# Retrieval of experts by quarters of 32 slots, with separate rings for the gathered u and v rows

## The diff under test

A retrieval now has 4 quarters of 2 heads (32 slots), each in 5 parts; `s_idx` counts quarters, and gathers of a quarter begin when it is there. Ahead of the loop only quarter 0 of tile 0 and one part of quarter 1 are retrieved; the rest of tile 0 hangs behind steps 1 to 16. The 8 buffers become two rings, `v_ring` in the lower half and `u_ring` in the upper half of the same memory. What lay in the upper half goes elsewhere (`hT`, `subk_b`, `qpT`, `SC_0`), and the first gather waits for the projection of tiles 0 and 1 (`s_mo` 2) and for its quarter; the wait for PE's queries and scores (`s_qf`, `s_sf` 8) stands at step 6. Two steps of v are gathered at steps 6 and 7, the others from step 10 on as before. The mixing pieces of tiles 2 and 3 begin at step 14 in place of step 6, their tail is packed from step 42 on, and the sample's compression begins at step 60 in place of 56. One buffer holds the two halves of `w1` in turn where there were two.

```diff
-        pq = Place(half_at)
-        pq.take(1024)
-        hT = [arena[:, k:k + 1024].rearrange("p (c s) -> p c s", c=KC) for k in (mid + 3072, front + 3072)]
-        subk_b = pq.take(2048).rearrange("p (g k) -> p g k", g=16)
-        qpT = pq.take(2048).rearrange("p (g s) -> p g s", g=16)
-        SC_0 = pq.take(2048).rearrange("p (g k) -> p g k", g=16)
+        hT = [arena[:, k:k + 1024].rearrange("p (c s) -> p c s", c=KC) for k in (kept, front + 3072)]
+        subk_b = [mix_p[:, 2 * D:2 * D + 512], mix_p[:, 3 * D:3 * D + 512], mix_p[:, D + 512:2 * D], tmpo_p]
+        subk_b = [a.rearrange("p (g k) -> p g k", g=4) for a in subk_b]
+        qpT = arena[:, tail_at - D:ring_at].rearrange("p (g s) -> p g s", g=16)
+        SC_0 = arena[:, mid + 3072:mid + 5120].rearrange("p (g k) -> p g k", g=16)
...
-        uv = [p6.take(2 * D) for _ in range(NR)]
+        v_ring = [p6.take(D) for _ in range(NR)]
+        u_ring = [p6.take(D) for _ in range(NR)]
...
+        def v_at(h):
+
+            if h in (V_FIRST, V_FIRST + 1):
+                return h - V_FIRST
+            return h - LAG_V if h >= LAG_V + 2 else None
...
-        PER_R, PER_RS = 16, 7
-        U_ALONE = 6
-        AFTER = [U_ALONE + k for k in range(K0)]
-        AFTER += [56 + 2 * st + (0, 0, 1)[k] for st in range(DB) for k in range(3)]
-        AFTER += [72 + 2 * st + (0, 0, 1)[k] for st in range(DB) for k in range(3)]
+        R_FRONT = [(0, 0, k) for k in range(4)] + [(0, 1, 0)]
+        R_SEQ = [(0, 1, 1), (0, 1, 2), (0, 1, 3), (0, 0, 4), (0, 1, 4)]
+        R_SEQ += [(t, q, k) for t in range(PT) for q in range(4) if (t, q) > (0, 1) for k in range(5)]
+        R_SEQ += [(PT, 0, k) for k in range(5)]
+
+        AFTER = [14 + k for k in range(K_MIX)]
+        AFTER += [42, 42, 43, 43, 44, 45, 46, 46, 47, 47, 48]
+        AFTER += [48 + k for k in range(K0 - K_MIX - 11)]
+        AFTER += [60 + 7 * st // 4 + (0, 0, 1)[k] for st in range(DB) for k in range(3)]
+        AFTER += [75 + 7 * st // 4 + (0, 0, 1)[k] for st in range(DB) for k in range(3)]
...
-        R_AFTER = [U_ALONE + 2 + 4 * k // 3 for k in range(PER_R)]
-        R_AFTER += [49, 50, 51, 52, 53, 54, 54, 55, 55, 56, 56, 57, 58, 59, 60, 61]
-        R_AFTER += [62, 62, 63, 64, 65, 65, 66, 67, 68, 69, 70, 70, 71, 72, 73, 73]
-        R_AFTER += [120, 120, 121, 121, 122, 122, 123]
+        R_AFTER = [1, 2, 4, 6, 7] + [8, 9, 10, 11, 12] + [12, 13, 14, 15, 16]
+        R_AFTER += [n + k for n in (17, 24, 31, 38) for k in range(5)]
+        R_AFTER += [52, 53, 54, 55, 56, 57, 58, 59, 60, 60, 61, 62, 63, 64, 65, 65, 66, 67, 68, 69]
+        R_AFTER += [70, 71, 72, 73, 74, 74, 75, 76, 77, 78, 78, 79, 80, 81, 82, 83, 84, 85, 86, 87]
+        R_AFTER += [120, 120, 121, 122, 123]
+        V_FIRST = 6
...
-            sp.dma_start(W1_s[0], i["w1"][0].rearrange("p (k n) -> p k n", k=16)).then_inc(s_w1, 16)
-            sp.wait_ge(s_tk, PT)
-            sp.dma_start(W1_s[1], i["w1"][1].rearrange("p (k n) -> p k n", k=16)).then_inc(s_w1, 16)
-
-            sp.wait_ge(s_hp, 2 * len(CSTEPS))
+            sp.dma_start(W1_s, i["w1"][0].rearrange("p (k n) -> p k n", k=16)).then_inc(s_w1, 16)
+            sp.wait_ge(s_hp, 2 * (NC_P + DB))
+            sp.dma_start(W1_s, i["w1"][1].rearrange("p (k n) -> p k n", k=16)).then_inc(s_w1, 16)
+
+            sp.wait_ge(s_hp, 2 * len(CSTEPS))
+            sp.wait_ge(s_tk, PT)
+            sp.wait_ge(s_dot, r_step(PT - 1, 3, 4) + 3)
...
-            pool.wait_ge(s_cpv, 2)
-            for z in range(2):
-                nc.gpsimd.memset(spread_w[z], 0.0).then_inc(s_sz, 1)
-            pool.wait_ge(s_qf, 8)
-            pool.wait_ge(s_idx, 1)
-            load_u(0)
-            for h in range(N_STEP - 1):
-                if h == 0:
+            pool.wait_ge(s_mo, 2)
+            for h in range(-1, N_STEP - 1):
+                if h + 1 < N_HALL:
+                    if (h + 1) % 8 == 0:
+                        pool.wait_ge(s_idx, (h + 1) // 8 + 1)
+                    load_u(h + 1)
+                if h == V_FIRST:
+                    pool.wait_ge(s_qf, 8)
                     pool.wait_ge(s_sf, 8)
-                if h + 1 < N_HALL:
-                    if h + 1 in H0:
-                        pool.wait_ge(s_idx, H0.index(h + 1) + 1)
-                    load_u(h + 1)
-                if h >= LAG_V:
-                    load_v(h - LAG_V)
+                    for z in range(2):
+                        nc.gpsimd.memset(spread_w[z], 0.0).then_inc(s_sz, 1)
+                if v_at(h) is not None:
+                    load_v(v_at(h))
```

More of the change, by code:

```diff
@@ L419, in program @@
         slot_a = ps.take(2048)
-        VCm = ps.take(DB * 128).rearrange("p (b c) -> p b c", b=DB)
+        WV_f = ps.take(DB * 128)
         slot_b = ps.take(2048)
@@ L429, in program @@
         PTs = arena[:, pts_at:pts_at + 17 * P].rearrange("p (k r) -> p k r", k=17)
-        W1_s = [arena[:, mid + 4096 * v:mid + 4096 * v + 4096].rearrange("p (k n) -> p k n", k=16) for v in range(2)]
-        pa = Place(mid, mid + 2 * 16 * 256)
+        W1_s = arena[:, mid:mid + 4096].rearrange("p (k n) -> p k n", k=16)
+        VCm = arena[:, mid + 4096:mid + 5120].rearrange("p (b c) -> p b c", b=DB)
+        pa = Place(mid, mid + 4096)
         Sslc = pa.take(PAST + NS)
@@ L437, in program @@
         g4 = pa.take(248)
+        g3f = pa.take(24)
+        pa = Place(mid + 5120, mid + 8192)
         OE = pa.take(512)
-        g3f = pa.take(24)
         KTw = pa.take(512)
         WK = [pa.take(512) for _ in range(2)]
-        WV = [pa.take(512) for _ in range(4)]
+        WV = [pa.take(512) for _ in range(2)] + [WV_f[:, 0:512], WV_f[:, 512:1024]]
         wq_s = [w_half(front), w_half(mid)]
@@ L617, in program, with r_step @@
         AFTER += [111 + k for k in (0, 2, 2, 3, 4, 5, 6, 7, 8, 8)]
-        R_AFTER = [U_ALONE + 2 + 4 * k // 3 for k in range(PER_R)]
-        R_AFTER += [49, 50, 51, 52, 53, 54, 54, 55, 55, 56, 56, 57, 58, 59, 60, 61]
-        R_AFTER += [62, 62, 63, 64, 65, 65, 66, 67, 68, 69, 70, 70, 71, 72, 73, 73]
-        R_AFTER += [120, 120, 121, 121, 122, 122, 123]
+        R_AFTER = [1, 2, 4, 6, 7] + [8, 9, 10, 11, 12] + [12, 13, 14, 15, 16]
[4 more added lines that the diff above has]
+        V_FIRST = 6
         assert len(AFTER) == N_PIECES and AFTER == sorted(AFTER) and AFTER[-1] < N_HP - 1
-        assert len(R_AFTER) == (PT - 1) * PER_R + PER_RS and R_AFTER == sorted(R_AFTER)
-        assert all(R_AFTER[PER_R * t - 1] < H0[t] - 1 for t in range(1, PT)) and R_AFTER[-1] < N_HP - 1
+        assert len(R_AFTER) == len(R_SEQ) and R_AFTER == sorted(R_AFTER)
+        assert all(R_AFTER[R_SEQ.index((t, q, 3))] < H0[t] + 8 * q - 1 for t, q, k in R_SEQ if k == 3)
+        def r_step(t, q, k):
+            return R_AFTER[R_SEQ.index((t, q, k))]
         USES = {NC_P + st: K0 + PER_STEP * st for st in range(NC_S)}
@@ L636, in retrievals_at @@
         def retrievals_at(h):
-            return [k for k in range(len(R_AFTER)) if R_AFTER[k] == h]
+            return [R_SEQ[k] for k in range(len(R_AFTER)) if R_AFTER[k] == h]
         NORMS = [("in", 0), ("in", 1)]
@@ L704, in rest_sync @@
             sp.wait_ge(s_mo, 2)
-            sp.dma_start(subk_b, i["subk"]).then_inc(s_sk, 16)
+            for k in range(4):
+                sp.dma_start(subk_b[k], i["subk"][:, 4 * k:4 * k + 4]).then_inc(s_sk, 16)
             for q4, done in ((2, 1), (3, 2), (1, 5), (0, 6)):
@@ L710, in rest_sync @@
             sp.wait_ge(s_cou, PT)
-            sp.wait_ge(s_idx, 2)
+            sp.wait_ge(s_tk, 2)
             load_w_out(wout_l)
@@ L778, in load_chunk @@
                 if last is None and SLOT[n] == 0:
-                    pool.wait_ge(s_idx, PT)
+                    pool.wait_ge(s_idx, 4 * PT)
                 elif last is None:
@@ L795, in rest_gpsimd @@
                 else:
-                    h = (R_AFTER[3 * PER_R - 1] + 2, AFTER[K0 - 2] + 2, AFTER[K0 - 2] + 2)[SLOT[n]]
+                    h = (r_step(PT - 1, 3, 3) + 2, AFTER[K0 - 2] + 2, AFTER[K0 - 2] + 2)[SLOT[n]]
                 assert h < AFTER[used], (n, h, AFTER[used])
@@ L806, in load_u @@
                 for r in range(4):
-                    nc.gpsimd.indirect_dma_start(uv[buf(h, r)][:, 0:D], None, half_rows,
+                    nc.gpsimd.indirect_dma_start(u_ring[buf(h, r)], None, half_rows,
                                                  bass.IndirectOffsetOnAxis(eidx_u[:, t % 2, s0 + r:s0 + r + 1], 0))\
@@ L1073, in rest_tensor @@
                     fl = fill8(x_sb[:, 1, :], P)
-                    pe_eng.wait_ge(s_sk, 16)
+                    pe_eng.wait_ge(s_sk, 64)
                 if nq >= 1:
@@ L1081, in rest_tensor @@
                         g = 4 * q4 + j
-                        last = mm(PB[2 + (nq - 1) % 4][:, j * P:(j + 1) * P], qpT[:, g, :], subk_b[:, g, :])
+                        last = mm(PB[2 + (nq - 1) % 4][:, j * P:(j + 1) * P], qpT[:, g, :], subk_b[q4][:, j, :])
                     last.then_inc(s_sf, 1)
@@ L1170, in front_pieces @@
```

(101 more changed lines are left out.)

5 lines of the change are left out of this document (2 added, 3 removed).

## What the kernel has to compute

```python
def block_tail(x, mix, w_out, ln_g, ln_b, w_pq, sub_keys, u_tab, v_tab):
    h = layer_norm(ALPHA * x + mix @ w_out, ln_g[0], ln_b[0])
    return layer_norm(ALPHA * h + peer_ffn(h, w_pq, sub_keys, u_tab, v_tab), ln_g[1], ln_b[1])

def peer_ffn(x, w_pq, sub_keys, u_tab, v_tab):   # per block of 128 tokens
        q = (xb @ w_pq).reshape(PEER_BLOCK, PEER_HEADS, 2, PEER_QDIM // 2)
        s = jnp.einsum('phcd,hckd->phck', q, sub_keys).astype(jnp.float32)
        ts, ti = lax.top_k(s, PEER_TOPK)
        cand = ts[:, :, 0, :, None] + ts[:, :, 1, None, :]
        cidx = ti[:, :, 0, :, None] * N_KEYS + ti[:, :, 1, None, :]
        fs, fpos = lax.top_k(cand.reshape(PEER_BLOCK, PEER_HEADS, -1), PEER_TOPK)
        eidx = jnp.take_along_axis(cidx.reshape(PEER_BLOCK, PEER_HEADS, -1), fpos, axis=-1)
        g = jax.nn.softmax(fs, axis=-1)
        u = u_tab[eidx]
        v = v_tab[eidx]
        a = jax.nn.gelu(jnp.einsum('pd,phkd->phk', xb, u).astype(jnp.float32), approximate=False)
        return jnp.einsum('phk,phkd->pd', (g * a).astype(v.dtype), v)
```

## Baseline

| What | Value |
|---|---|
| Time, median of 3 runs | 2168.47 us (2164.18 to 2172.65) |
| Profiled execution: its own time, its span | 2173.1 us, 2171.3 us |
| Busy PE, DVE, ACT, POOL | 1517.5, 1230.9, 344.9, 1185.3 us |
| DMA over the span | 698.17 MB, mean 322 GB/s |
| First and last gather of u issued | 504.4 us, 2093.5 us |
| Gathers of u and of v (L807, L822) | 544 and 544, 1056 and 1043 ns mean |

### One profiled run, no edit

One profiled execution on the slowest core, in us unless ns is written; L12 is line 12 of the kernel. 1 busy time (PEld: TensorE's weight loads), 2 busy tenths in 40 slices (PEclk: granted clock), 3 DMA queues, 4 the chain that ended last, 5 costly groups with the idle time before them and its releaser, 6 DMA issues.

```text
span 2171.3 us, 21050 instructions
## 1 busy us (share of the span) xinstructions
PE 1517.5 (70%) x7484; PEld 885.2 (41%) x7484; DVE 1230.9 (57%) x2892; ACT 344.9 (16%) x748; POOL 1185.3 (55%) x1132
## 2 busy tenths in 40 slices
PE   7999998990565754747749887899575672753344
PEld 6544766690332321215527665676242241110000
DVE  3532772287887884564578669444455463538431
ACT  1221333110220310010011211111230320010000
POOL 0000000005777777776777777577577676657774
PEclk9999856895576765878969998899787786885556
DMA  4212771246999989999999999799999999999997
GB/s 143 78 63 78 46 275 68 112 155 217 345 405 391 381 321 399 409 403 401 397 412 337 390 412 410 306 410 410 369 409 411 410 396 416 413 407 391 410 371 286
DMA packets 203974, 698.17 MB, mean 322 GB/s; under 512 B 38176, under 2 KB 52192, under 8 KB 195360
## 3 DMA queue, kind: packets, MB, share of 16 engines
q0 software_dynamic: 161504, 604.58, 71.4%
q1 hardware_dynamic: 42368, 92.27, 13.0%
HBM read 690.38 MB, written 10.55 MB: 323 GB/s over the span
## 4 chain that ended last, share of the span: by engine, by line
POOL 34%; PE 25%; DMA 16%; issue 12%; DVE 11%; ACT 1%; SPq 1%; POOLq 0%; DVEq 0%; ACTq 0%
POOL arena L822 18%; POOL arena L807 15%; PE bank L852 14%; DMA arena<-in_uv,arena 12%; PE bank L2187 8%; PE bank L864 2%; DVE arena L2095 2%; DMA arena<-in_w_pq 2%; DVE arena L1830 1%; POOL arena L786 1%; DVE arena L1827 1%; DMA arena<-in_kwin 1%; SPq L2162 1%; DVE arena L1882 1%; DVE arena L1883 1%
## 5 line engine op out<-in xcount | busy, mean ns | idle before, releaser
L852 PE MATMUL bank<-arena 128*32 128x512 f32 (+11 forms) x5682 | 1121.2, 540 | 416.6 <-DMA arena<-in_uv,arena 329.1
L2095 DVE CUSTOM_DVE_ANT_0 arena<-arena 128x1024 f32<-128x1024 f32 x544 | 659.0, 1226 | 595.3 <-DMA arena<-in_uv,arena 584.5
L852 PEld LDWEIGHTS bank<-arena 128*128 128x128 f32 (+3 forms) x5682 | 623.3, 169 | 873.7 <-issue 705.9
L807 POOL DMA_INDIRECT arena<-in_uv,arena x544 | 574.7, 1056 | 287.3 <-issue 164.1
L822 POOL DMA_INDIRECT arena<-in_uv,arena x544 | 567.2, 1043 | 284.5 <-issue 154.7
L864 PE MATMUL bank<-arena 128*128 128x128 f32 (+2 forms) x736 | 142.6, 341 | 199.2 <-ACT arena L1526 104.2
L2187 PE MATMUL bank<-arena 128*128 128x272 f32 (+7 forms) x960 | 257.1, 458 | 18.0 <-DMA arena<-in_xT 7.7
L864 PEld LDWEIGHTS bank<-arena 128*128 128x128 f32 (+2 forms) x736 | 101.8, 176 | 262.0 <-ACT arena L1526 112.0
L2187 PEld LDWEIGHTS bank<-arena 128*128 128x128 f32 (+2 forms) x960 | 154.0, 189 | 117.4 <-issue 85.2
L772 POOL DMA_DIRECT2D arena<-out_p_kc x2 | 1.4, 688 | 318.6 <-DMA out_s_C<-arena 318.6
L1382 ACT ACTIVATE arena<-bank 128x512 f32<-128x512 f32 (+6 forms) x230 | 113.4, 521 | 326.7 <-PE bank L864 239.0
(11 more groups left out here) (251 smaller groups left out, 699.6 us busy)
## 6 DMA issues: line engine op xcount, KB each, us to landing
arena<-in_w_pq SPq DMA_DIRECT2D x10, 2048.0 KB, 10.4
arena<-in_uv,arena POOLq DMA_INDIRECT x1088, 9.9
arena<-in_w_out SPq DMA_DIRECT2D x6, 2048.0 KB, 11.2
arena<-in_w_in SPq DMA_DIRECT2D x5, 2048.0 KB, 7.7
arena<-in_w SPq DMA_DIRECT2D x4, 2048.0 KB, 12.5
arena<-in_w_pq SPq DMA_DIRECT2D x8, 1024.0 KB, 19.0
arena<-in_subk SPq DMA_DIRECT2D x3, 1024.0 KB, 9.3
arena<-in_xT SPq DMA_DIRECT2D x2, 1088.0 KB, 7.5
```

The costliest lines, as they stand in the source:

```text
L807: nc.gpsimd.indirect_dma_start(uv[buf(h, r)][:, 0:D], None, half_rows, bass.IndirectOffsetOnAxis(eidx_u[:, t % 2, s0 + r:s0 + r + 1], 0))\
L852: return te.matmul(out, l, r, start=start, stop=stop)
L2095: last = ve.tensor_tensor_reduce(out=uv[b][:, 0:D], in0=uv[b][:, 0:D], in1=x_sb[:, t, :], scale=1.0, scalar=0.0, op0=ALU.mult, op1=ALU.add ...
```

## Forecast, written ahead of the run

The prediction took full DMA engines, mostly carrying 1088 unchanged gathers, as the bound from 590 to 2100 us. A lead of about 55 us less 10 us for denser pieces gave 2168 - 45 = 2123 us, range 2095 to 2158 us.

## Timing with the edit

The kernel now needs 0.68% more time.

The changed kernel takes 2181.92 us (median of 8 runs, 2176.26 to 2188.42), the kernel before in the same comparison 2167.6 us: ratio 1.0068, 95% interval 1.0050 to 1.0086. It is slower by about 14 us, where 45 us less were forecast.

The account below looks back on a forecast made before the run.

Parts of the forecast that it names:

- The start: Before the loop: retrieving only the first quarter lets gathers begin at about 459 us, 45 us earlier than 504.4 us.
- a lead would pass through to the end: From 590 to 2100 us: DMA engines are full at 394 GB/s, so the gather stream's beginning and early feeding set the end.
- The lead after the start: By 590 us: 81 gathers issued against about 38 before, 43 more, worth about 55 us.
- limited by VectorE at 9.3 us each: Some ten steps after the first gather: dot products 5.2 us plus part of a retrieval, about 4 us, with 4 gathers each.
- The deduction for the denser pieces: Behind the start: later, denser attention and compression pieces, small VectorE instructions and singly loaded w_phi halves take off 10 us.
- The named way to the other side: From step 42: denser pieces make TensorE the limit, v halves free late, end about 2185 us; slower had chance 0.05.

## Looking back

### Why the prediction was wrong

**Main cause.** The change was slower because it lost more in the middle of the kernel than its early start had won. It was 24 us ahead after eight steps, and from step 8 to step 88 it took 31 us longer than the kernel before (980.7 against 949.3 us); within that, 38 us were lost where the sample's compression runs, between steps 60 and 88 (378.9 against 341.0 us). Two things in the changed kernel cost this much, by experiment. The first is a wait of ScalarE: each quarter's gate exponential stands at the end of the step in which VectorE prepares it, so ScalarE waits there, and the copies that TensorE needs wait behind it, up to 9.1 us. Moved two steps later, with nothing left out, the kernel took 2161.6 us in place of 2181.9; with the wait alone put back at the old places it took 2183.7 us. The second is the placement of the pieces: less densely laid out, with the exponentials where the change has them, it took 2168.2 us. With both, 2151.3 us, 0.76% below the kernel before, and steps 8 to 88 took 953.9 us, which leaves 5 us of the 31.

**What is not shown of it.** The kernel before has such waits too, fewer and longer: two exponentials of a whole tile in that stretch, one with 21.9 us of TensorE's idle time, and 28.9 us of TensorE waiting for ScalarE's copies in all, against 27.9 us in the changed kernel. No run moved the exponentials in the kernel before. So the wait is worth 20 us of the changed kernel's time, but how much of this the change added is open. The density was tried in the kernel before as well, where it cost 10 us.

**The start was right.** Forecast: first gather at about 459 us. It was issued at 460.0 us. That a lead would pass through to the end was right as well: with the start held back by 31 us the changed kernel took 25 us longer.

**The lead after the start was mis-sized.** Forecast: step 10 at about 552 us and 81 gathers issued by 590 us against 38 before, a lead of 43, some 55 us. Step 10's first u gather came at 547.6 us and 76 gathers were out by 590 us, so the side of the changed kernel was nearly right. But the kernel before had 56 out, not 38. Its profile had told so: from 520 to 590 us alone POOL had 46 instructions. I had taken its first steps as slow as the changed kernel's, when with u alone, and no retrieval part on VectorE behind these steps, it took 6.4 us a step (51.1 us for eight), where the changed one takes 9.0 us (71.7 us for eight). The lead was 20 gathers, some 26 us at the forecast's 1.3 us a gather; by the issue times of the steps it was 24 us at step 8, 19 at step 20 and 30 at step 60. So some 30 of the 55 us were never there. The forecast also let these steps be limited by VectorE at 9.3 us each, which was right for the changed kernel.

**The deduction for the denser pieces was mis-sized.** Forecast: 10 us off for density, added VectorE instructions and the single buffer for the weights of the compression. Measured: 31 us from step 8 to step 88. The density alone, put into the kernel before, did cost 10 us, and in the changed kernel the placement cost 14 us. The term that was missing is ScalarE's wait, 20 us. The forecast had no wait of ScalarE in it at all: splitting the retrieval also splits this handshake, and the exponential per tile became four per tile, each behind a step's dot products and a retrieval part. I weighed only the added instructions, and these are small: ScalarE's 17 exponentials are 3.9 us of work, with 252.1 us of idle time in front of them (five before, with 85.4 us).

**The named way to the other side was half right.** It said that TensorE with denser pieces would free v buffers late and eat the lead, with an end near 2185 us. The waits show it: between 1107 and 1505 us the v gathers wait for TensorE 70.4 us, 24.9 us before. But by the two experiments the larger part (20 us against 14 us) was a wait of ScalarE and no TensorE work, and a chance of 0.05 was too low: I argued from TensorE's average room over 1510 us (busy 1001 us), though in the compression stretch of the kernel before it was busy 337 of 398 us, at a granted clock of 0.91, and had less.

**Argued, not tried.** The late exponentials and the less dense layout together leave 7 us of the 38 between steps 60 and 88, and 5 us of the 31 between steps 8 and 88, one profile each, which is too little to put down to anything. The single buffer for the weights is not likely in it: no wait of TensorE is put down to its loads in the changed kernel, 4.8 us to one in the kernel before. The added VectorE parts were not taken apart. Nor is it shown that the 18 us by which the kernel with both edits beats the kernel before are all of the early start; the late exponentials could have helped that kernel too.

### What to carry to other kernels

Cutting a stage finer to start earlier also multiplies the handshakes inside it. List the engines whose queue a part passes through, and try each cross-engine wait a step or two behind the work that feeds it, as it holds up whatever else that queue carries. And before a lead is counted, read the busiest stretch behind it by its own window, not by the average of the loop: pieces that are moved to make room for an early start land somewhere.

### What was not expected of the hardware

A wait on ScalarE can be cheap or dear depending on what it waits for. Eight waits for the next step's dot products cost nothing measurable in the kernel before (ratio 1.0001) and at most a few us with denser pieces (1.0055 against 1.0049), while in the changed kernel the waits of 16 quarters for the retrieval part behind such dots cost 22 us (2183.7 against 2161.6 us). One reason may be that ScalarE's own copies come after about the same time anyway, and only the part on top of the dots (L1879 to L1899, 6 us in the timeline from 1162.5 to 1168.5 us) is exposed. That was not tried, and the two kinds of wait were put into different kernels.

Table loads on ScalarE took 1.28 us each and went from 45 to 59 in the change, and one more exponential per quarter, with 9 more loads, moved the kernel by 1 us (2162.5 against 2161.6 us, from different sessions). The Trainium skill, in "ScalarE: Activation LUTs", section "What ACT_TABLE_LOAD costs", gives about 1283 ns for the load and about 1380 ns of drain with it. The trace agrees on the load but shows no such drain here: the exponential ends at 1443.41 us, the load runs from 1443.43 to 1444.71 us, and the next activation starts at 1444.72 us.
